# Delta-rule recurrence of a hybrid block: masked products replaced by predicated copies, masks moved into the clamps, two scalings moved to ScalarE

**Profiler page.** How to read it: one execution, slowest core, us unless ns; L and a number is a source line. 1 busy time by engine, 2 the same in 40 slices (tenths; PEclk the granted TensorE clock), 3 DMA queues, 4 the chain that set the end, 5 groups by cost and what they waited for, 6 DMA issues and landing times. The chain is left out here.

```text
span 4136.9 us, 46884 instructions
## 1 busy us (share of the span) xinstructions
PE 3564.7 (86%) x15832; PEld 2566.3 (62%) x15833; DVE 1646.0 (40%) x2202; ACT 1557.5 (38%) x2693; POOL 1130.2 (27%) x939
## 2 busy tenths in 40 slices
PE   6999999999688787888878799997499999999980
PEld 5778888888576676766767445454355555555550
DVE  5443000000287888878778134443411111111115
ACT  4563000111356666665665112222133323333336
POOL 5121111111265656556565111120010111010110
PEclk9999999999898898898989899997699999999995
DMA  6112222222301101201200512210565465666828
GB/s 197 46 61 77 76 76 76 71 66 76 86 24 48 48 25 42 54 24 38 56 22 16 200 41 102 101 41 21 198 235 203 181 240 199 240 238 255 305 109 330
DMA packets 239974, 470.02 MB, mean 114 GB/s; under 512 B 22640, under 2 KB 101488, under 8 KB 231536
## 3 DMA queue, kind: packets, MB, share of 16 engines
q1 hardware_dynamic: 221136, 400.14, 28.4%
q0 software_dynamic: 18720, 68.17, 4.4%
HBM read 365.51 MB, written 102.76 MB: 113 GB/s over the span
## 5 line engine op out<-in xcount | busy, mean ns | idle before, releaser
L1029 POOL TENSOR_TENSOR C_att<-C_sig,C_prod 128x512 f32<-128x512 f32 (+2 forms) x320 | 357.5, 1124 | 269.7 <-DVE C_prod L1112 191.3
L332 PE MATMUL B_bank_acc<-h_h_hi,B_w_hi 128*128 128x512 f32 x1376 | 371.2, 392 | 0.0
L332 PE MATMUL B_bank_acc<-h_h_lo,B_w_hi 128*128 128x512 f32 x1376 | 367.8, 389 | 0.0
L332 PE MATMUL B_bank_acc<-h_h_hi,B_w_lo 128*128 128x512 f32 x1376 | 367.8, 389 | 0.0
L1997 PE MATMUL G_bank_g<-w_wg,G_hT 128*128 128x512 f32 x704 | 322.1, 612 | 45.1 <-issue 27.5
L2002 PE MATMUL G_bank_u<-w_wu,G_hT 128*128 128x256 f32 x1408 | 311.1, 379 | 0.0
L2014 PE MATMUL G_bank_y<-w_wd,G_aT 128*128 128x512 f32 x704 | 309.4, 592 | 0.0
L2002 PEld LDWEIGHTS G_bank_u<-w_wu,G_hT 128*128 128x128 f32 x1408 | 267.5, 190 | 55.1 <-issue 21.0
L1112 DVE TENSOR_TENSOR_SCAN C_prod<-C_keep,C_prod 128x513 f32<-128x513 f32 x192 | 299.8, 1562 | 1.0 <-DVE C_be L1230 0.3
L332 PEld LDWEIGHTS B_bank_acc<-h_h_hi,B_w_hi 128*128 128x128 f32 x1376 | 258.3, 188 | 57.0 <-issue 3.8
L332 PEld LDWEIGHTS B_bank_acc<-h_h_hi,B_w_lo 128*128 128x128 f32 x1376 | 258.3, 188 | 53.8
(11 more groups left out here) (342 smaller groups left out, 6696.3 us busy)
## 6 DMA issues: line engine op xcount, KB each, us to landing
w_wg<-in_we_gate_dram SPq DMA_DIRECT2D x32, 2048.0 KB, 10.6
w_wu<-in_we_up_dram SPq DMA_DIRECT2D x32, 2048.0 KB, 15.5
w_wd<-in_we_down_dram SPq DMA_DIRECT2D x32, 2048.0 KB, 20.1
proj_d<-B_cols_area SPq DMA_DIRECT2D x44, 1024.0 KB, 4.4
B_w<-in_w_in_dram SPq DMA_DIRECT2D x44, 512.0 KB, 4.5
E_gates<-proj_d SPq DMA_DIRECT2D x16, 1024.0 KB, 8.0
H_y<-y_d SPq DMA_DIRECT2D x16, 1024.0 KB, 20.5
C_d_qkvT<-proj_d SPq DMA_DIRECT2D x16, 768.0 KB, 4.7
```

The costliest lines, as they stand in the source:

```text
L332: last = nc.tensor.matmul(acc[s][j][:, :], x[s][:, k, :], y[:, k, j * BLK:(j + 1) * BLK], start=(k == 0 and n == 0), stop=(k == KD - 1 and ...
L1029: nc.gpsimd.tensor_tensor(att[s % NATT][:, first:BLK], sig[s % NSIG][:, first:BLK], prod[s % NPROD][:, first + 1:BLK + 1], ALU.mult).then_ ...
```

**Starting point.**

| | us |
|---|---|
| median of 3 runs | 4140.33 (4140.13 to 4144.76) |
| the profiled execution | 4138.7 |
| its span | 4136.9 |
| PE / DVE / ACT / POOL busy in the span | 3564.7 / 1646.0 / 1557.5 / 1130.2 |
| start of the first and the last chunk (E) | 1127.9 / 2221.9 |

**Task.**

```
g = cumsum(g); gamma = exp(where(incl, g_i - g_j, -inf))
a   = where(strict, beta * (k k^T) * gamma, 0)
sol = triangular_solve(a, rhs, lower, unit_diagonal)      # (I + a)^-1
qk  = where(incl, (q k^T) * gamma, 0)
step: v_new = u - w state;  o = q_dec state + qk v_new
      state = state * exp(g_last) + k_dec^T v_new
```

**Modification.** All in `phase_mix`:

- Masks of a level are read as unsigned integers and serve as the predicate of a copy. `X` and `XT` begin as unit matrices (two ScalarE copies in step 0); level 0 is copied in from `A` (SBUF) and its transpose (b1); every P step copies the product from PSUM where the mask is set, in place of a subtraction. `Y` is made with the whole `AT`; `ATm` is gone. `A` carries minus beta.
- The masks of `gN` and `gT` go into the clamps (a scalar_tensor_tensor each, with a constant tile); the three GpSimd products are gone. `A` is made by four instructions, one for each head, with beta as the scalar of each.
- `glB` is replaced by a 128 x 4 tile `g_now`, spread by the access pattern of the weights.
- `Sdec` and `kd` are made on ScalarE, four instructions each.
- The steps: X is now made in step 2, XT in step 3; levels begin at step 4 instead of 5; `v_turned` stands behind the P products in step 5, `v_part` in step 5, and Y in step 6 waits for `v_copied`; `vnew` and the state are at steps 16 and 17, the norm stays at 19.
- Ahead of each predicated copy on VectorE stands a semaphore increment (`fill`).

```diff
         def lev(l, transposed):
             at = K_LEV + (2 * l + transposed) * P
-            return const[:, at:at + P]
+            return bc_mid(const[:, at:at + P].bitcast(U32), H)
...
-        Y_AT = {5 + 2 * (l - 1): l for l in range(1, NLEV)}
-        P_AT = {6 + 2 * (l - 1): l for l in range(1, NLEV)}
-        GATE_AT, A_AT, QK_AT, TA_AT, X_AT, V_AT = 1, 2, 3, 3, 4, 4
-        TV_AT, R_AT, TK_AT, VN_AT, DS_AT, OSS_AT, OUT_AT = 7, 9, 11, 17, 18, 19, 13
+        Y_AT = {4 + 2 * (l - 1): l for l in range(1, NLEV)}
+        P_AT = {5 + 2 * (l - 1): l for l in range(1, NLEV)}
+        GATE_AT, A_AT, TA_AT, V_AT = 1, 2, 3, 5
+        TV_AT, R_AT, TK_AT, VN_AT, DS_AT, OSS_AT, OUT_AT = 6, 8, 10, 16, 17, 19, 12
...
-                            heads(b3, lambda h: hs(glB, h), lambda h: inc).then_inc(s["GR_ok"], 1)
+                            heads(b3, lambda h: g_now[:, h:h + 1].to_broadcast([P, P]),
+                                  lambda h: inc).then_inc(s["GR_ok"], 1)
...
-                            heads(b2, lambda h: hs(ATm[l - 1], h), lambda h: hs(X, h)).then_inc(s["Y_mm"], 1)
+                            if at == V_AT + 1 and (c == 0 or more):
+                                pe.wait_ge(v_copied, head * NV + (c + 2))
+                            heads(b2, lambda h: hs(AT, h), lambda h: hs(X, h)).then_inc(s["Y_mm"], 1)
...
                             heads(b1, lambda h: hs(Y, h), lambda h: hs(XT, h)).then_inc(s["P3_mm"], 1)
+                            if at == V_AT:
+                                if c == 0:
+                                    v_turned(head, 1)
+                                elif more:
+                                    v_turned(head, 2)
...
+                        if at == 0:
+                            act.wait_ge(s["vn_mm"], before)
+                            for y in (X, XT):
+                                nc.scalar.activation(quad(y[:, :]), bc_mid(ident, H), ACT.Copy).then_inc(s["unit_ok"], 1)
...
-                            nc.scalar.activation(gN[:, :], gN[:, :], ACT.Exp, scale=-1.0).then_inc(s["gNe_ok"], 1)
+                            nc.scalar.activation(gN[:, :], gN[:, :], ACT.Exp).then_inc(s["gN_ok"], 1)
...
+                            if at == TV_AT:
+                                act.wait_ge(s["S_ok"], before + 1)
+                                for h in range(H):
+                                    nc.scalar.activation(hs(Sdec, h), hs(S[c], h), ACT.Copy,
+                                                         scale=egl[:, ds(head * (2 * H) + (c * H + h), 1)]).then_inc(s["Sdec_ok"], 1)
+                            elif at == TK_AT:
+                                act.wait_ge(s["Tk_ok"], now)
+                                act.wait_ge(s["dS_mm"], before)
+                                for h in range(H):
+                                    nc.scalar.activation(hs(kd, h), hs(b3, h), ACT.Copy,
+                                                         scale=kdec[:, ds(head * (2 * H) + (c * H + h), 1)]).then_inc(s["kd_ok"], 1)
...
-                            nc.gpsimd.tensor_tensor(quad(gN[:, :]), quad(gN[:, :]), bc_mid(low, H), ALU.mult).then_inc(s["gNl_ok"], 1)
...
-                            nc.gpsimd.tensor_tensor(quad(gN[:, :]), quad(gN[:, :]), bc(cols(beta, c), P), ALU.mult).then_inc(s["gN_ok"], 1)
...
-                            nc.gpsimd.tensor_tensor(quad(gT[:, :]), quad(gT[:, :]), bc_mid(inc, H), ALU.mult).then_inc(s["gT_ok"], 1)
...
-                            for l in (2 * (at - X_AT) + 1, 2 * (at - X_AT) + 2):
-                                nc.gpsimd.tensor_tensor(quad(ATm[l - 1][:, :]), quad(AT[:, :]), bc_mid(lev(l, 1), H),
-                                                        ALU.mult).then_inc(s["ATm_ok"], 1)
...
-                            nc.gpsimd.tensor_tensor(quad(Sdec[:, :]), quad(S[c][:, :]), bc(cols(egl, c), P), ALU.mult).then_inc(s["Sdec_ok"], 1)
...
+                        if at == GATE_AT and (c == 0 or more):
+                            pool.wait_ge(s["GR_ok"], now)
+                            nc.gpsimd.tensor_copy(g_now[:, :], glog[:, ds(head * (2 * H) + (c + 1) * H, H)]).then_inc(s["g_ok"], 1)
...
-                            v.tensor_scalar(gN[:, :], E[:, :], 0.0, None, ALU.max).then_inc(s["Emm_ok"], 1)
-                            v.tensor_scalar(gT[:, :], E[:, :], 0.0, None, ALU.min).then_inc(s["Emm_ok"], 1)
+                            v.scalar_tensor_tensor(quad(gN[:, :]), quad(E[:, :]), -1.0, bc_mid(neg, H), ALU.mult, ALU.min).then_inc(s["Emm_ok"], 1)
+                            v.scalar_tensor_tensor(quad(gT[:, :]), bc_mid(low, H), MASKED, quad(E[:, :]), ALU.mult, ALU.min).then_inc(s["Emm_ok"], 1)
...
-                            v.tensor_tensor(A[:, :], b1[:, :], gN[:, :], ALU.mult).then_inc(s["A_ok"], 1)
+                            for h in range(H):
+                                v.scalar_tensor_tensor(hs(A, h), hs(b1, h), nbeta[:, ds(head * (2 * H) + (c * H + h), 1)], hs(gN, h),
+                                                       ALU.mult, ALU.mult).then_inc(s["A_ok"], 1)
...
+                            dve.sem_inc(s["fill"], 1)
+                            v.copy_predicated(quad(X[:, :]), lev(0, 0), quad(A[:, :])).then_inc(s["X_ok"], 1)
+                        elif at == TA_AT:
                             dve.wait_ge(s["AT_ok"], now)
-                            v.tensor_tensor(quad(XT[:, :]), quad(AT[:, :]), bc_mid(lev(0, 1), H), ALU.mult).then_inc(s["Xm_ok"], 1)
-                            v.tensor_tensor(quad(X[:, :]), quad(A[:, :]), bc_mid(lev(0, 0), H), ALU.mult).then_inc(s["Xm_ok"], 1)
-                            dve.wait_ge(s["Xm_ok"], head * 4 + 2 * c + 2)
-                            for y in (XT, X):
-                                v.tensor_tensor(quad(y[:, :]), bc_mid(ident, H), quad(y[:, :]), ALU.subtract).then_inc(s["X_ok"], 1)
-                            if c == 0 or more:
-                                v_part(head, c + 1)
+                            dve.sem_inc(s["fill"], 1)
+                            v.copy_predicated(quad(XT[:, :]), lev(0, 1), quad(b1[:, :])).then_inc(s["X_ok"], 1)
...
                                 dve.wait_ge(s["P2_mm"], head * (2 * L - 2) + c * (L - 1) + l)
-                                v.tensor_tensor(X[:, :], X[:, :], b3[:, :], ALU.subtract).then_inc(s["lev_ok"], 1)
+                                dve.sem_inc(s["fill"], 1)
+                                v.copy_predicated(quad(X[:, :]), lev(l, 0), quad(b3[:, :])).then_inc(s["lev_ok"], 1)
                             dve.wait_ge(s["P3_mm"], head * (2 * L) + c * L + l)
-                            v.tensor_tensor(XT[:, :], XT[:, :], b1[:, :], ALU.subtract).then_inc(s["lev_ok"], 1)
+                            dve.sem_inc(s["fill"], 1)
+                            v.copy_predicated(quad(XT[:, :]), lev(l, 1), quad(b1[:, :])).then_inc(s["lev_ok"], 1)
```

More of the change, by code:

```diff
@@ L636, in phase_mix @@
         qkvT = ph.sb("d_qkvT", [P, 3 * W])
-        zT, glB, E, gN, gT, EG, A, AT, X, XT, Y = (tile(n) for n in ("zT", "glB", "E", "gN", "gT", "EG", "A", "AT", "X", "XT", "Y"))
-        ATm = [tile(f"ATm{l}") for l in range(1, NLEV)]
+        zT, E, gN, gT, EG, A, AT, X, XT, Y = (tile(n) for n in ("zT", "E", "gN", "gT", "EG", "A", "AT", "X", "XT", "Y"))
         qkT, qd, kd, vb, rhs, vnew, Sdec, o_raw, o_sq, rB, o_out = (
@@ L641, in phase_mix @@
         S = [tile("S0"), tile("S1")]
-        gc, gl, eg, egl, kdec, be = (ph.sb(s, [P, NT * H]) for s in ("gc", "gl", "eg", "egl", "kdec", "be"))
-        gdn = ph.sb("gdn", [P, 1])
+        gc, gl, eg, egl, kdec, be, nbeta = (ph.sb(s, [P, NT * H]) for s in ("gc", "gl", "eg", "egl", "kdec", "be", "nbeta"))
+        gdn, g_now = ph.sb("gdn", [P, 1]), ph.sb("g_now", [P, H])
         b1, b2, b3 = (ph.bank(f"b{j}") for j in (1, 2, 3))
@@ L859, in delta @@
                             elif at == TK_AT + 1:
-                                pe.wait_ge(s["kd_ok"], now)
+                                pe.wait_ge(s["kd_ok"], now * H)
                             elif (at, c) == (OUT_AT + 1, 1):
@@ L967, in delta @@
                             nc.scalar.activation(Y[:, :], b2[:, :], ACT.Copy).then_inc(s["Y_ok"], 1)
+                            if at == TV_AT:
[9 more added lines that the diff above has]
+                                                         scale=kdec[:, ds(head * (2 * H) + (c * H + h), 1)]).then_inc(s["kd_ok"], 1)
+                        elif at == V_AT and (c == 0 or more):
+                            v_part(head, c + 1)
                         elif at == VN_AT:
@@ L1082, in body @@
                         stages(delta, n)
-                nc.gpsimd.tensor_copy(quad(glB[:, :]), bc(glog[:, 0:H], P)).then_inc(s["glB_ok"], 1)
+                nc.gpsimd.tensor_copy(g_now[:, :], glog[:, 0:H]).then_inc(s["g_ok"], 1)
                 nc.gpsimd.memset(S[0][:, :], 0.0).then_inc(s["S_ok"], 1)
@@ L1160, in delta @@
```

(21 more changed lines are left out.)

49 lines of the change are left out of this document (9 added, 40 removed).

**Forecast.** VectorE was taken to bound each chunk's start, TensorE the rest. 5.85 − 1.8 − 0.7 + 0.3 + 0.5 = 4.15 us a chunk, × 16 = 66 us less: 4074 us; 8-in-10 range 4025 to 4145.

**Outcome.**

| | before | after |
|---|---|---|
| median, us | 4140.23 (4 runs) | 4042.68 (4 runs, 4040.61 to 4044.92) |
| profiled execution / its span | 4138.7 / 4136.9 | 4042.22 / 4040.4 |
| DVE / ACT / POOL busy | 1646.0 / 1557.5 / 1130.2 | 1568.8 / 1605.1 / 843.3 |

A forecast was written before the change was run, and what follows sets the result against it.

The forecast's parts named there:

- What bounds it: Mix phase: VectorE's chain bounds a chunk's start, TensorE (95% busy) the rest; the wait for C_v is only the last link.
- The head's size: From E to the first Y copy: 20.85 us before, 15.0 after, so 5.85 us less a chunk.
- the 0.6 for contention: Chunk start: 0.6 us added to 14.4 for two-tensor operations that meet a GpSimd operation, giving 15.0.
- The price of the copy: Levels: each subtraction becomes a predicated copy from PSUM, taken at the same 0.68 us, so change 0.
- the dear case: P steps: predicated copies cost more, 1.27 us each like the scan, making the kernel 56 us slower, 4196; chance 0.13.
- its slope: P steps: any excess per predicated copy counts 13 times a chunk; from 1.0 us a copy on, the change loses.
- Paid back: Behind the chunk's start: 1.8 us for one attention step more, 0.7 for the v transposes now on busy TensorE.
- GpSimd's silence: TensorE's stretch of a chunk: work taken off VectorE and GpSimd buys little there, 0.3 us a chunk.
- What the prediction made of the clamps: Chunk start: by the skill's exclusion rule the clamps lose, since they go from one SBUF tensor to two.
- the 20.85 us: Measured average stretch from E to ScalarE's copy of the first Y before the change, 22.3 even and 19.4 odd.
- The second rival: Whole chunk: GpSimd nearly silent, scans drop to 1.27 us, TensorE alone bounds; 65.9 us a chunk, 4028 us; chance 0.22.
- The clock: TensorE's granted clock, 0.70 in the waiting stretch and 0.94 in the busy one: a shorter wait gives 0.5 us back.

The follow-up runs named there:

- the run with both put back: Kernel after, with level 0 again made by four VectorE products and additions and the six GpSimd mask products put back unread: 4146.9 us, ratio 1.0015.

**Why the prediction was right, and where it missed.**

**What bounds it.** Confirmed. The head was a chain of VectorE work and C_v only its last link: moving the v work alone gave nothing.

**The head's size is the term that was off:** 5.85 us forecast, 8.0 measured (20.7 to 12.7 on average). The even chunk's 14.4 is what the sum gave before the 0.6 for contention, but partly by luck. In the even head of the windows above, the clamp into gN took 2.04 us where 0.75 was priced, and one scan 2.11 where 1.43 was:

```profile
1257.35 2.04 DVE L1135 SCALAR_TENSOR_TENSOR C_d_gN<-C_d_E,all_const 128x512 f32<-128x512 f32 x1
...
1262.03 2.11 DVE L1100 TENSOR_TENSOR_SCAN C_prod<-C_keep,C_prod 128x513 f32<-128x513 f32 x1
```

Two narrow low parts (0.39 and 0.26 where 0.66 was priced), two scans alone at 1.27 and the overlap named below gave that back. The odd chunk took 11.0, and the timeline of VectorE there, the first steps after E at 1319.81, shows why. (This one took 12.0, as the copy into XT waits 1.45 us for AT; the other five took 10.8.)

```profile
1321.74 0.48 DVE L1100 TENSOR_TENSOR_SCAN C_prod<-C_keep 128x129 f32<-128x129 f32 x1
...
1323.32 0.74 DVE L1100 TENSOR_TENSOR_SCAN C_prod<-C_keep 128x257 f32<-128x257 f32 x1
...
1324.57 1.11 DVE L1145 SCALAR_TENSOR_TENSOR C_d_A<-C_bank_b,C_nbeta,C_d_gN 128x128 f32<-128x128 f32 x4
1325.60 0.68 DVE L1149 SCALAR_TENSOR_TENSOR C_d_qkT<-C_bank_b,C_d_gT 128x512 f32<-128x512 f32 x1
1326.19 0.73 DVE L1153 COPY_PREDICATED C_d_X<-all_const,C_d_A 128x512 f32<-128x512 uint32 x1
1326.82 1.00 DVE L1100 TENSOR_TENSOR_SCAN C_prod<-C_keep 128x385 f32<-128x385 f32 x1
...
1329.85 0.74 DVE L1157 COPY_PREDICATED C_d_XT<-all_const,C_bank_b 128x512 f32<-128x512 uint32 x1 [1.45 <-ACT C_d_AT L962]
```

I had priced every scan at the full width's median, 1.43. The three here take 0.48 + 0.74 + 1.00 = 2.2, not 4.3. Besides, records of neighbours overlap: the 0.68 us of qkT is followed 0.59 us later. A sum of durations over some 15 instructions is about 1 us too long.

**The price of the copy.** 0.73 us, against 0.68 taken; the dear case is refuted, and its slope confirmed: a doubled copy costs in full. So the small excess should count too: as an estimate, 11 × 0.05 = 0.55 us a chunk, 9 us. No run isolates it.

**Paid back.** 2.5 less 0.8 forecast, 1.3 measured (1.6 in the levels, −0.3 at the end). With the old order of steps the levels took what they had taken before the change, though the v work had come into them. So what they pay for is mainly the attention step that moved into them; the 0.7 us counted for the v transposes doesn't show as a cost of its own. Waits for v_copied, which I put at 0, were 2.4 us in all.

**GpSimd's silence** I counted at 0.3 us a chunk. The masks put back cost 74 us, 4.6 a chunk, and the masks taken out of the kernel before gave 50. The rule of the Trainium skill ("SBUF — State Buffer", "Who interferes with whom") that a Vector instruction with two SBUF inputs and a GpSimd instruction that reads SBUF exclude each other agrees with these rows: X's product and difference take 1.10 and 0.69 us without ATm and 1.76 and 1.67 with it. What the prediction made of the clamps does not hold. As an operation with one tensor, the clamp into gN already took 0.43 us alone and up to 1.76 beside `att` in the kernel before; with two it takes 0.69 alone and up to 2.04. So it got 0.26 us dearer in either case, but it did not begin to wait.

Much of this effect was inside the 20.85 us from which I subtracted, so the sum held it there without naming it. What it left out is that a late `att` would have stopped TensorE in the shorter chunk. This cost hardly shows in the kernel before, where TensorE waited 1.2 us in all for `att` from 1200 to 2180 us: its slow head gave GpSimd the time, as the run with both put back shows.

**The second rival.** Its time, 4028, was nearer than mine, and its chunk of 65.9 us is close to the measured 66.4, but not by its mechanism. VectorE is 98% busy in the head, and each copy made twice cost in full, so TensorE alone is not the bound. Scans did not drop to 1.27 either. The median did, from 1.43 to 1.28, but the mean of the full-width scans with a carry fell only from 1.55 to 1.50. In the kernel before, the 48 that had no GpSimd operation beside them took 1.27 to 1.29 us, and of the 93 above 1.5 us only 35 had an ATm product beside them; in the kernel after there are 74 such, and the other 118 run mostly beside `att`, which stayed, and take 1.64 on average. And of the 20 scans of a chunk only 14 are of full width, so the 3.2 us that the prediction set for them was too high from the start.

**The clock.** Over six windows of 140 us the granted clock was 0.94 to 0.96, where it was 0.88 to 0.90 before, so on average nearer to the upper of its two levels, 2.4 GHz. I took 0.5 us a chunk for it. With the stretch after the first Y at 1.00 instead of 0.94 the levels still didn't shorten; the run with each copy made twice shows that they are tied to VectorE's copies. How much the clock alone gave was not isolated.

**ScalarE** was given 4.3 us a chunk (two unit copies of 0.64, four parts of 0.39 and four of 0.37) where I had 3.7; the scalings' share of it, put back, changes nothing that I can resolve, so counting it at 0 held.

**What to carry over.**

- Price a chain from the rows of its own place: widths vary with the step, and the mean or median of a group is wrong for each half of a pattern that alternates. 
- A helper engine that seems idle enough may hold up others in two ways: inside their instructions (look for one operation at 0.7 and 1.8 us), and by its own lateness once the rest gets faster. Put its work back unread to see it.
- Where two engines are tied step by step, an instruction added on the less busy one can count in full, as the doubled copies did here.
- Parts of a change need not add up: put back one by one, five of them cost 41, 74, 10, 5 and 5 us, more than the whole gain of 97.5.

**What the runs showed of the hardware.**

- A predicated copy of 128 x 512 fp32 words takes 0.73 us, whether its data are in PSUM (726 and 731 ns) or, as for X, in SBUF (714 to 734 ns in all 16). In none of the 16 was a GpSimd operation running beside it, so how it fares in contention stays open.
- Small parts are dear: A's four parts of 128 x 128, with a scalar from SBUF, take 0.34 us each, where the low part of the same size takes 0.26; but they start 0.26 us apart.
- ScalarE's four parts with a scale per partition take 0.37 (kd) and 0.39 us (Sdec) each, not the 0.30 that the 128-wide sigmoid had suggested; four in a row take 1.14 (kd) and 1.27 us (Sdec).
- Weights read from one column, spread over 128 by a stride of 0 (g_now), load in 0.19 us (median), as those from the full tile glB did before.
- A clamp of 128 x 512 from SBUF with a single tensor takes 0.43 us alone and up to 1.76 beside a GpSimd product.
